# Normalisation in a two-layer PEER trunk: a full-width inverse root instead of a spread diagonal, and a final norm over three engines

## The chip, the cores and the metric

The kernel runs on one core of one Trainium2 chip. Its engines are TensorE (PE in the profile, its weight loads PEld), VectorE (DVE), ScalarE (ACT), GpSimd (POOL) and the queue of SyncE (SP), which issues most transfers. The metric is the device time of one execution in microseconds, lower is better. Inputs and outputs are float32.

## The reference, cut to what matters

```python
def rmsnorm(x, g):
    y = xf * lax.rsqrt(jnp.mean(xf * xf, axis=-1, keepdims=True) + EPS)
    return (y * g.astype(jnp.float32)).astype(x.dtype)
def modulate(h, shift, scale):
    return h * (1.0 + scale[:, None, :]) + shift[:, None, :]
...
for i in range(DEPTH):                       # 2 layers, 256 tokens, 1024 channels
    h = modulate(rmsnorm(x, norm1_g[i]), sh1, sc1)
    y = short_conv_mixer(...) if i % N_MIXERS == 0 else pool_mixer(...)
    x = x + g1[:, None, :] * y
    h = modulate(rmsnorm(x, norm2_g[i]), sh2, sc2)
    x = x + g2[:, None, :] * peer_ffn(h, ...)
return rmsnorm(x, final_g)
```

There are five norms: two in each layer and the final one. `peer_ffn` picks 16 of 16384 experts for each of 8 heads and token; the kernel computes it densely, over all 128x128 experts, with a gate that is zero for the experts not picked.

## The kernel before

The residual X is kept transposed: 128 partitions hold channels, in DC = 8 blocks of T = 256 tokens each. Weights come as tiles of 128x1024 (512 KB) through a ring of four: SP loads a tile (`raw`), ScalarE rounds it to fp32r (`high`, line 461), VectorE takes the rest (`low`, line 725, in `slot` and `rest_of`), TensorE multiplies high x high, high x low and low x high (`three`, line 1382; `side_by_side`, line 1399). All orders are written out by hand, engine by engine, with semaphores between them. VectorE's `slot(n)` makes the low part of the tile three ahead.

A norm k (0 to 4) goes like this. ScalarE squares the eight blocks. TensorE sums them over the channels in `token_sums`: for each half of 128 tokens the squares are the weights and one column of ones is streamed, so that the sums of 128 tokens stand in one column of `gp[:, 0, 0:2]`. ScalarE takes the root of these two columns (`sd`, line 500), VectorE the reciprocal (`rstd`, line 777) and multiplies the identity by each column (`diag`, line 780). TensorE multiplies the diagonals by ones (`spread`, line 1339), which puts the inverse root of every token into every partition, in `gp[:, 0, T:2T]`. VectorE then forms block by block X times weight times inverse root (`scaled`, line 803); for norms 0 to 3 ScalarE adds the shift and rounds (`mov_h`, line 513), VectorE takes the rest (`rest`, line 809), and TensorE's `first_two` (line 1356) multiplies the first two weight tiles with it. `keep_warm(n)` issues n matmuls on zeros (line 1313) while TensorE has nothing else. In the final norm `scaled` writes the result, and SP sends it out two blocks at a time (line 405).

Besides its own work VectorE has other duties inside a norm: in norm 0 the modulation products `head_mod` (lines 745, 746) ahead of and behind the reciprocal and `rest_of(0)` ahead of `scaled`; in norms 0 to 3 the weight `gs` (line 789); in norm 2 `finish_mod` and a `rest_of` of one tile.

The second half of PEER (`down`) has 128 tiles a layer. For each, VectorE makes the rest of the activations (`low_weight`, line 1199) and multiplies the gates in (`weigh_first`, line 1079). The gates of the second 128 tokens are scattered by TensorE: VectorE builds one-hot tables (`hots`, lines 1055 to 1061, `hot1_ready`), TensorE multiplies them (`scatter`, line 1518), VectorE multiplies the activations by the result (`weigh`, line 1073). `two_sets` is two `weigh` and two `hots`. In `down` TensorE scatters two sets behind tile 1 of each eight tiles, and VectorE's `two_sets` stands behind tile j with j % 8 == 2. The twelve matmuls of a `down` tile are on line 1569.

## Time and profile before

| | us |
|---|---|
| median of three runs | 1831.64 (1829.47 to 1831.69) |
| the profiled execution | 1831.79, its span 1830.0 |
| PE busy, matmul | 1798.5 (98% of the span) |
| DVE busy | 1465.8 (80%) |
| ACT busy | 927.5 (51%) |
| POOL busy | 547.7 (30%) |
| DMA | 404.34 MB, 221 GB/s over the span |

The table is section 1 of the page and the times of the runs. A share of busy time is a mean over very different stages: around a norm TensorE has little to do and waits for a chain of short instructions on four engines, elsewhere it is hardly ever idle.

### The profile page before, as it was taken

Reading aid. Unit: us, or ns where it says so; the run is one execution under the profiler, and the core shown is the slowest. Engines: PE = TensorE matmul, PEld = TensorE weight load, DVE = VectorE, ACT = ScalarE, POOL = GpSimd, SP = SyncE. Lnnn points to the kernel's source line nnn. Section 1 sums busy time; section 2 is a strip of 40 time slices with the busy share of each in tenths; the row PEclk is TensorE's granted clock in tenths of the full one; section 3 lists DMA queues with packets and bytes.
Section 4 is the critical chain, followed back from the end, with each engine's and each line's share of the span. In section 5 each row is a group of like instructions: output and inputs, shape, how many; then the busy total and the mean of one; then the engine's idle time right before and its main releaser. Section 6 shows DMA issues by size and latency. Waiting matters only on the chain.

```text
span 1830.0 us, 35724 instructions
## 1 busy us (share of the span) xinstructions
PE 1798.5 (98%) x12373; PEld 1625.9 (89%) x12373; DVE 1465.8 (80%) x2754; ACT 927.5 (51%) x1441; POOL 547.7 (30%) x393
## 2 busy tenths in 40 slices
PE   6999999999999999999999999999999999999998
PEld 6998999999888888888889999999988888888887
DVE  7997689997787888788878768999777788875555
ACT  3344455555555444444555546555555544445543
POOL 1000037778862111000000002777787521110000
PEclk9999999999999999999999999999999999999999
DMA  8898779767665766788845745766766677665552
GB/s 318 323 346 304 263 253 248 194 173 185 183 162 176 241 229 224 276 334 315 316 153 194 260 157 163 194 172 184 186 176 169 173 248 224 225 232 189 191 194 92
DMA packets 148974, 404.34 MB, mean 221 GB/s; under 512 B 50592, under 2 KB 50976, under 8 KB 148256
## 3 DMA queue, kind: packets, MB, share of 16 engines
q1 hardware_dynamic: 105456, 384.21, 59.7%
q0 software_dynamic: 43008, 16.93, 8.5%
q10 hardware_dynamic: 432, 2.23, 0.3%
q8 instruction: 40, 0.66, 0.1%
q14 instruction: 38, 0.31, 0.1%
HBM read 383.25 MB, written 20.05 MB: 220 GB/s over the span
## 4 chain that ended last, share of the span: by engine, by line
PE 94%; DVE 4%; DMA 1%; ACT 1%; issue 0%; SPq 0%; DVEq 0%; ACTq 0%
PE acc L1569 37%; PE ps L1382 31%; PE ps L1399 8%; PE acc L1399 5%; PE ps L1402 4%; PE gp L1518 3%; PE acc L1402 2%; PE ps L1356 1%; DVE acts L746 1%; DVE low L725 1%; PE gp L1507 1%; PE gp L1296 1%; DMA acts<-w_mod 1%; DVE acts L1151 0%; DVE acts L803 0%
## 5 line engine op out<-in xcount | busy, mean ns | idle before, releaser
L725 DVE TENSOR_TENSOR low<-raw,high 128x1024 fp32r<-128x1024 f32 x596 | 726.7, 1221 | 265.0 <-ACT high L461 256.9
L461 ACT ACTIVATE high<-raw 128x1024 fp32r<-128x1024 f32 x593 | 626.5, 1057 | 414.6 <-PE acc L1569 336.2
L426 POOL DMA_INDIRECT table<-added x256 | 473.7, 1851 | 768.1 <-DVE added L944 628.1
L1569 PE MATMUL acc<-high,mov 128*128 128x512 f32 x2048 | 637.2, 390 | 1.6 <-DVE mov L1199 1.4
L1382 PE MATMUL ps<-mov,high 128*128 128x256 f32 x3296 | 600.0, 285 | 1.8 <-DVE acts L1110 1.4
L1382 PEld LDWEIGHTS ps<-mov,high 128*128 128x128 f32 x3296 | 517.3, 193 | 2.3 <-DVE low L725 1.5
L1382 PE MATMUL ps<-mov,low 128*128 128x256 f32 x1648 | 468.2, 284 | 0.0
L1569 PEld LDWEIGHTS acc<-high,mov 128*128 128x128 f32 x2048 | 384.5, 188 | 83.3 <-issue 2.6
L1569 PE MATMUL acc<-low,mov 128*128 128x512 f32 x1024 | 398.4, 389 | 0.0
L1382 PEld LDWEIGHTS ps<-mov,low 128*128 128x128 f32 x1648 | 318.1, 193 | 0.0
L1569 PEld LDWEIGHTS acc<-low,mov 128*128 128x128 f32 x1024 | 192.3, 188 | 38.8
L595 ACT ACTIVATE acts<-ps 128x256 f32<-128x256 f32 x160 | 61.2, 382 | 196.8 <-PE ps L1382 192.1
L1399 PE MATMUL ps<-mov,high 128*128 128x512 f32 x592 | 149.1, 394 | 0.0
L438 POOL DMA_DIRECT2D mov<-table x96 | 51.7, 539 | 250.5 <-DVE acts L1079 226.1
L1399 PEld LDWEIGHTS ps<-mov,high 128*128 128x128 f32 x592 | 106.3, 189 | 19.3
L746 DVE SCALAR_TENSOR_TENSOR acts<-acts,cact 128x1024 f32<-128x1024 f32 x86 | 110.0, 1279 | 4.5 <-DMA acts<-w_mod 4.0
L1199 DVE TENSOR_TENSOR mov<-acts,mov 128x256 fp32r<-128x256 f32 x256 | 106.5, 418 | 2.3 <-ACT mov L648 2.3
L648 ACT ACTIVATE mov<-acts 128x256 fp32r (+1 forms) x256 | 101.8, 400 | 12.0 <-DVE acts L1079 12.0
L1399 PE MATMUL acc<-mov,high 128*128 128x512 f32 x384 | 97.0, 394 | 0.0
L1402 PEld LDWEIGHTS ps<-mov,low 128*128 128x128 f32 x592 | 80.7, 190 | 5.9
L476 ACT ACTIVATE acts<-ps 128x256 f32 (+1 forms) x76 | 29.3, 386 | 106.1 <-PE ps L1402 101.5
L1402 PE MATMUL ps<-mov,low 128*128 128x256 f32 x592 | 82.5, 282 | 0.0
(139 smaller groups left out, 1387.5 us busy)
## 6 DMA issues: line engine op xcount, KB each, us to landing
raw<-up SPq DMA_DIRECT2D x256, 512.0 KB
raw<-down SPq DMA_DIRECT2D x256, 512.0 KB
acts<-w_mod SPq DMA_DIRECT2D x84, 512.0 KB, 5.1
raw<-query SPq DMA_DIRECT2D x32, 512.0 KB
table<-hot SPq DMA_DIRECT2D x32, 512.0 KB, 6.5
raw<-conv_in SPq DMA_DIRECT2D x24, 512.0 KB
mov<-table POOLq DMA_DIRECT2D x96, 128.0 KB, 3.8
acts<-w_mod SPq DMA_DIRECT2D x6, 1024.0 KB, 15.4
```

Of the source, the lines that this page charges most:

```text
L426: nc.gpsimd.indirect_dma_start(table[layer], bass.IndirectOffsetOnAxis(ap=DEST[:, col:col + 1], axis=0), GT0[:, col:col + 1], None, comput ...
L461: nc.scalar.activation(flat(high[s]), tile_row(s), ACT.Copy).then_inc(high_ready, 1)
L595: nc.scalar.activation(A[:, bass.ds(i * (RING * T) + (first + s) * T, T)], ps[:, s % 2, 0:T], ACT.Gelu).then_inc(evac_act, 1)
L648: nc.scalar.activation(mov_h[:, s], A[:, bass.ds(g * T, T)] if not isinstance(g, int) else A[:, g * T:(g + 1) * T], ACT.Copy).then_inc(wh_ ...
L725: nc.vector.tensor_tensor(flat(low[n % RING]), tile_row(n % RING), flat(high[n % RING]).bitcast(F32), ALU.subtract).then_inc(low_ready, 1)
L746: return nc.vector.scalar_tensor_tensor(macc[:, m], tile, c, macc[:, m], ALU.mult, ALU.add)
L1199: nc.vector.tensor_tensor(mov_l[:, s], A[:, g * T:(g + 1) * T], mov_h[:, s].bitcast(F32), ALU.subtract).then_inc(wl_ready, 1)
L1382: ins = nc.tensor.matmul(dst, w[s][:, c], m[:, mv], start=(first and n == 0), stop=(last and n == 2), skip_group_check=skip)
L1399: nc.tensor.matmul(b, high[s][:, c], flat(mov[:, c]), start=(c == 0), stop=(c == DC - 1), skip_group_check=True)
L1402: ins = nc.tensor.matmul(b[:, 0:T], low[s][:, c], mov_h[:, c], start=False, stop=(c == DC - 1), skip_group_check=True)
L1518: ins = nc.tensor.matmul(gp[:, u, j * HALF:(j + 1) * HALF], hot2[:, u, j // 2, :, j % 2], hot1[:, u, j // 2, n, :, j % 2], start=(n == 0), ...
L1569: ins = nc.tensor.matmul(acc[:, b, :], w[:, s, tok], flat(v[s])[:, cols], start=(opening and n == 0), stop=(closing and n == 2), skip_grou ...
```

## The change

All five norms lose the diagonal and the spread. `token_sums` now takes ones (128x128) as weights and streams the 256 columns of squares, so that the sum over channels of every token appears in every partition at once, in `gp[:, 0, T:2T]`. Root and reciprocal are then taken of 128x256 elements, in `sd` in SBUF, and `scaled` reads `sd` where it read PSUM.

In the final norm VectorE scales six blocks. ScalarE multiplies blocks 6 and 7 of X by the weights and GpSimd multiplies those by the inverse root; SP's last transfer waits for GpSimd.

Besides that: in norm 0 `rest_of(0)` and the taking over of the shift stand behind the second `scaled` block (before: ahead of the first and behind the fourth); norms 1 and 3 have `keep_warm(17)` in place of 12 ahead of the spread and 13 behind it (norm 2 keeps its 4 and 13, now in one row); in the first eight `down` tiles the scatter stands behind tile 2 and `two_sets` behind tile 3, each one tile later.

```diff
@@ gpsimd, at its end
+            pool.wait_ge(inverse, 1)
+            for c in (DC - 2, DC - 1):
+                pool.wait_ge(final_g, c - (DC - 2) + 1)
+                y = A[:, B0 + c * T:B0 + (c + 1) * T]
+                nc.gpsimd.tensor_tensor(y, y, sd, ALU.mult).then_inc(pool_scaled, 1)
@@ sync
             for n in range(4):
-                sp.wait_ge(xr_done, 4 * DC + 2 * n + 2)
+                if n < 3:
+                    sp.wait_ge(xr_done, 4 * DC + 2 * n + 2)
+                else:
+                    sp.wait_ge(pool_scaled, 2)
@@ scalar, norm(k)
-                nc.scalar.activation(sd, gp[:, 0, 0:TC], ACT.Sqrt, bias=eps[:, 0:1],
+                nc.scalar.activation(sd, gp[:, 0, T:2 * T], ACT.Sqrt, bias=eps[:, 0:1],
                                      scale=1.0 / D).then_inc(sd_done, 1)
                 if k == 4:
+                    for c in (DC - 2, DC - 1):
+                        nc.scalar.activation(A[:, B0 + c * T:B0 + (c + 1) * T], X[:, c], ACT.Copy,
+                                             scale=sm[:, C_FG + c:C_FG + c + 1]).then_inc(final_g, 1)
                     return
@@ vector, norm(k)
-                link(nc.vector.reciprocal(rstd, sd))
-
-                for tc in range(TC):
-                    nc.vector.tensor_scalar(diag[:, tc], eye, rstd[:, tc:tc + 1], None, ALU.mult
-                                            ).then_inc(diag_done, 1)
+                link(nc.vector.reciprocal(sd, sd))
+                if k == 4:
+                    dve.sem_inc(inverse, 1)
...
-                if k == 0:
-                    rest_of(0)
...
-                dve.wait_ge(spread_done, k + 1)
...
-                    nc.vector.scalar_tensor_tensor(dst, X[:, c], weight[:, c:c + 1], gp[:, 0, T:2 * T], ALU.mult,
+                    nc.vector.scalar_tensor_tensor(dst, X[:, c], weight[:, c:c + 1], sd, ALU.mult,
                                                    ALU.mult).then_inc(xr_done, 1)
...
-                for c in range(DC):
-                    if k == 0 and c == DC // 2:
+                for c in range(DC if k < 4 else DC - 2):
+                    if k == 0 and c == 2:
+                        rest_of(0)
                         shift_last()
                     scaled(c)
@@ vector, down
-                    if j % 8 == 2:
+                    if j % 8 == (2 if j >= 8 else 3):
                         two_sets(1, j // 8 * 2)
@@ tensor
             def token_sums(src, first, last):
-                for tc in range(TC):
-                    ins = nc.tensor.matmul(gp[:, 0, tc:tc + 1], src[:, tc * P:(tc + 1) * P], ones[:, 0:1],
-                                           start=(first and tc == 0), stop=last, skip_group_check=True)
+                ins = nc.tensor.matmul(gp[:, 0, T:2 * T], ones[:], src, start=first, stop=last,
+                                       skip_group_check=True)
...
-                spread(2 * layer)
...
-                keep_warm(12)
-                spread(2 * layer + 1)
-                keep_warm(13)
+                keep_warm(17)
...
                             down_tile(0, s, 8, s == 0)
-                            if s == 1:
+                            if s == 2:
                                 scatter(1, 0, 0, 2)
                                 scatter(1, 0, 1, 2)
...
-            spread(4)
```

On VectorE the head of the program, norm 0, reads as follows before the change (the reciprocal is of `sd`, `low<-raw,high` is `rest_of`):

```order
L777 RECIPROCAL acts<-acts 128x2
L780 TENSOR_SCALAR acts<-sm,acts 128x128 x2
L745 TENSOR_SCALAR acts<-acts,cact 128x1024
L746 SCALAR_TENSOR_TENSOR acts<-acts,cact 128x1024 x7
L766 TENSOR_TENSOR mod<-gp,sm 128x8
L789 SCALAR_TENSOR_TENSOR gs<-mod,sm 128x8
L725 TENSOR_TENSOR low<-raw,high 128x1024
L803 SCALAR_TENSOR_TENSOR acts<-acts,gs,gp 128x256 x4
L766 TENSOR_TENSOR mod<-gp,sm 128x8
L803 SCALAR_TENSOR_TENSOR acts<-acts,gs,gp 128x256 x4
```

And so with the change:

```order
L789 RECIPROCAL acts<-acts 128x256
L757 TENSOR_SCALAR acts<-acts,cact 128x1024
L758 SCALAR_TENSOR_TENSOR acts<-acts,cact 128x1024 x7
L778 TENSOR_TENSOR mod<-gp,sm 128x8
L799 SCALAR_TENSOR_TENSOR gs<-mod,sm 128x8
L810 SCALAR_TENSOR_TENSOR acts<-acts,gs 128x256 x2
L737 TENSOR_TENSOR low<-raw,high 128x1024
L778 TENSOR_TENSOR mod<-gp,sm 128x8
L810 SCALAR_TENSOR_TENSOR acts<-acts,gs 128x256 x6
```

The two 128x128 products are gone, the reciprocal has 256 columns in place of 2, and the tile's rest has moved behind two blocks.

On TensorE the norm ahead of layer 1's query projection (norm 3) reads before the change (`gp` is the PSUM bank of the statistics, `zeros` the keep-warm matmuls):

```order
L1318 MATMUL gp<-ones,acts 128x1 x4
L1313 MATMUL acc<-zeros 128x128 x12
L1339 MATMUL gp<-acts,ones 128x128 x2
L1313 MATMUL acc<-zeros 128x128 x13
L1356 MATMUL ps<-mov,high 128x256
```

And with the change:

```order
L1326 MATMUL gp<-acts,ones 128x256 x2
L1321 MATMUL acc<-zeros 128x128 x17
L1356 MATMUL ps<-mov,high 128x256
```

Four one-column products have become two of 256 columns, and nothing of TensorE's stands between the statistics and the first weights but keep-warm matmuls.

## Rows read from the trace of the kernel before

**Rows 1.** The page: busy time of TensorE, chain that ended last, by engine.
```profile
PE 1798.5 (98%) x12373; PEld 1625.9 (89%) x12373; DVE 1465.8 (80%) x2754; ACT 927.5 (51%) x1441; POOL 547.7 (30%) x393
PE 94%; DVE 4%; DMA 1%; ACT 1%; issue 0%; SPq 0%; DVEq 0%; ACTq 0%
```
**Rows 2.** Waits of TensorE: line, waited for, us in total, times, longest.
```profile
PE gp L1518 <- DVE hot L1061: 2.8, 3, 1.1
```
**Rows 3.** Groups by line: reciprocals and a product of 8 columns; busy us, mean ns.
```profile
L734 DVE RECIPROCAL ctmp<-ctmp 128x8 f32<-128x8 f32 x1 | 0.2, 203 | 0.0
L777 DVE RECIPROCAL acts<-acts 128x2 f32<-128x2 f32 x5 | 0.8, 166 | 5.2 <-ACT acts L500 5.1
L926 DVE RECIPROCAL acts<-acts 128x2 f32<-128x2 f32 x16 | 2.3, 146 | 0.0
L735 DVE TENSOR_TENSOR cact<-ctmp,sm 128x8 f32<-128x8 f32 x1 | 0.2, 167 | 0.0
```
**Rows 4.** One line's durations: ScalarE from PSUM, 256 columns; ns min/median/max.
```profile
L595 ACT ACTIVATE acts<-ps x160: 366/384/387, 194.5 to 1306.1; 128x256 f32<-128x256 f32 x160
```
**Rows 5.** Chain that ended last around norm 3: start us, us, what.
```profile
1017.04 0.62 PE gp L1318 x4
...
1017.69 0.27 ACT acts L500
...
1017.98 0.17 DVE acts L777
...
1020.83 6.61 PE ps L1356 x48
```
**Rows 6.** Timeline of the same norm: start us, us, engine, line, op.
```profile
1019.55 3.22 DVE L803 SCALAR_TENSOR_TENSOR acts<-acts,gs,gp 128x256 f32<-128x256 f32 x8 [0.81 <-PE gp L1339]
```
**Rows 7.** Timeline of norm 1.
```profile
141.47 0.17 DVE L777 RECIPROCAL acts<-acts 128x2 f32<-128x2 f32 x1 [1.09 <-ACT acts L500]
...
143.34 3.22 DVE L803 SCALAR_TENSOR_TENSOR acts<-acts,gs,gp 128x256 f32<-128x256 f32 x8 [1.11 <-PE gp L1339]
```
**Rows 8.** Chain that ended last around norm 2.
```profile
950.22 0.48 DVE acts L780 x2
...
951.09 1.23 DVE low L725
952.31 0.40 DVE acts L803
```
**Rows 9.** Timeline of norm 0, and the first matmul behind `first_two`.
```profile
21.65 0.48 DVE L780 TENSOR_SCALAR acts<-sm,acts 128x128 f32<-128x128 f32 x2
...
44.86 0.47 PE L1382 MATMUL ps<-mov,high 128*128 128x256 f32 x2 [1.37 <-DVE acts L1110]
```
**Rows 10.** Timeline of the final norm.
```profile
1819.60 2.30 PE L1318 MATMUL gp<-ones,acts 128*128 128x1 f32 x16 [0.59 <-ACT acts L488]
...
1822.29 0.17 DVE L777 RECIPROCAL acts<-acts 128x2 f32<-128x2 f32 x1 [2.03 <-ACT acts L500]
...
1824.19 3.22 DVE L803 SCALAR_TENSOR_TENSOR acts<-acts,sm,gp 128x256 f32<-128x256 f32 x8 [1.22 <-PE gp L1339]
1825.10 2.68 SPq L405 DMA_DIRECT2D out<-acts  x4
```
**Rows 11.** Timeline of GpSimd at the start: a memset of 1024 columns.
```profile
4.64 0.95 POOL L416 MEMSET hot<- 128x1024 f32 x1
```
**Rows 12.** Timeline: full float32 products of 128 columns, eight records.
```profile
214.93 1.05 PE L1507 MATMUL gp<-acts 128*128 128x128 f32 x8
```
**Rows 13.** Stretch 1018.9 to 1022.3: busy us PE, PEld, DVE, ACT, POOL; granted clock; DMA.
```profile
1018.90:1022.30 3.40, 3.40 (x24) 3.15 (x23) 2.75 (x8) 2.17 (x6) 0.00 (x0) 0.50 0.89 370
```
**Rows 14.** Timeline of layer 0's first down tiles: a scatter, a later activation rest.
```profile
587.10 0.90 PE L1518 MATMUL gp<-hot 128*128 128x64 bf16 x24 [0.91 <-DVE hot L1061]
...
600.13 0.41 DVE L1199 TENSOR_TENSOR mov<-acts,mov 128x256 fp32r<-128x256 f32 x1
```
**Rows 15.** Chain that ended last, late in the last tile: ten matmuls of a down tile.
```profile
1814.80 2.28 PE acc L1569 x10
```

More of the change, by code:

```diff
@@ L166, in program @@
         sq = part(SQ0, DC * T).rearrange("p (c t) -> p c t", c=DC)
-        sd = part(10240, TC)
-        rstd = part(10240 + TC, TC)
         total = part(10240 + 3 * T, T)
-        diag = part(10240 + 2 * TC, T).rearrange("p (c t) -> p c t", c=TC)
+        sd = part(10240, T)
         vp = part(B0, 2 * (T + 2)).rearrange("p (s t) -> p s t", s=2)
@@ L238, in program @@
         warmed = sem("warmed")
+        final_g, inverse, pool_scaled = sem("final_g"), sem("inverse"), sem("pool_scaled")
         sq_done, stat_done, sd_done = sem("sq_done"), sem("stat_done"), sem("sd_done")
@@ L256, in program @@
         step = sem("step")
-        diag_done, spread_done = sem("diag_done"), sem("spread_done")
         total_done, half_done = sem("total_done"), sem("half_done")
@@ L1333, in total_sums @@
                 square_sums(k, DC - 1, DC)
-            def spread(k):
-                for tc in range(TC):
-                    pe.wait_ge(diag_done, TC * k + tc + 1)
-                    ins = nc.tensor.matmul(gp[:, 0, T + tc * P:T + (tc + 1) * P], ones[:], diag[:, tc],
-                                           start=True, stop=True)
-                ins.then_inc(spread_done, 1)
             moved = [0]
```

## The prediction

> **What bounds the kernel now.** I read the page first. TensorE is busy for 98% of the span, and the chain that ended last lies on it for 94% and on VectorE for 4% [rows 1]. So hardly anything can be won inside the long weight loops, and only two kinds of place are left. The first is the five norms, where the chain leaves TensorE for a run of short instructions. The second is single waits: TensorE's list of waits has one that this change touches, the scatter's matmuls waiting for VectorE's one-hot tables, 2.8 us in three waits [rows 2]. I then read the chain and the timeline of each norm, from the statistics to the first scaled block, since every microsecond between these two delays the first weights by as much.
>
> Take norm 3. The last sums run from 1017.04 for 0.62 us, the root starts at 1017.69, the reciprocal at 1017.98 [rows 5], the first scaled block at 1019.55 [rows 6]: 1.57 us from reciprocal to scaling, which the diagonals, the spread and its hand-overs fill. In norm 1 the same distance is 143.34 - 141.47 = 1.87 us [rows 7], in the final norm 1824.19 - 1822.29 = 1.90 us [rows 10]. In norms 0 and 2 it is different: VectorE's own work is the chain there, diagonals, `gs` and the tile's rest one behind the other, and the spread is hidden behind it [rows 8].
>
> **The price on which all hangs** is the reciprocal of 256 columns. The trace has none. It has three small ones: 2 columns in 166 ns (this chain) and in 146 ns (line 926), 8 columns in 203 ns, while an ordinary product of 8 columns takes 167 ns [rows 3]. So six more columns cost 37 ns, 6.2 ns each; and the 8-column form is longer than an ordinary instruction of its size, which hardly feels 8 columns. Taken at its word that is 0.166 + 254 x 0.0062 = 1.73 us. The lower bound is a plain pass over 256 columns, 3.22 / 8 = 0.40 us [rows 6]. The upper one takes the 146 ns form as the base: 9.5 ns a column, 2.56 us. I take 1.73, because the 8-column row is the only one that can show a slope. It is one single instruction of 203 ns, so this may be wrong, and both ends stay in the range.
>
> The Trainium skill, page "VectorE: DVE Perf Modes", section "The DVE is not a fixed-function vector unit", says that the reciprocal is an iterative divide with a repeat count of 8. If that means eight cycles a column at its 0.96 GHz, 256 columns are an estimated 2.1 us, and the sum below would be 2.0 us higher. If the repeats are spread over the slices of the pipeline, a column costs one cycle, and the rival "cheap reciprocal" holds. Rows 3 lie on the side of the first.
>
> **Sum, part by part,** against the profiled execution, 1831.79 us (the three runs have a median of 1831.64).
>
> The root is taken of 256 columns out of PSUM: such an instruction takes 0.38 us [rows 4] instead of 0.27 [rows 5], +0.12 in every norm where it is on the chain.
>
> The sums: per block there were four records of one column, there will be two with 256 columns of full float32. Eight records of 128 such columns take 1.05 us [rows 12], 0.13 each, so two of 256 take about 0.5 us against 0.62 for the last block now [rows 5]. I book nothing for norms 1 to 3. In the final norm sixteen records take 2.30 us [rows 10] and eight long ones some 2.1: -0.2.
>
> Norm 0. The root is long done there. VectorE loses 0.17 + 0.48 [rows 3, 9] and gains 1.73: +1.1. The moved `rest_of(0)` lets the first blocks go earlier, but VectorE's total up to the next tile is the same, and TensorE's first matmul behind `first_two` waits 1.37 us for VectorE [rows 9]. I book the move at 0; what hides it is exactly this wait. The +1.1 reaches TensorE in full.
>
> Norm 1. Behind the reciprocal only `gs` is left, priced as an 8-column instruction [rows 3], 0.17 with 0.06 of gaps: 0.12 + 1.73 + 0.23 = 2.08 against 1.87: +0.2.
>
> Norm 2. VectorE is the chain: +0.12 + 1.73 - 0.65 = +1.2. The tile's rest, 1.23 us [rows 8], stays ahead of the blocks and hides nothing any more.
>
> Norm 3. 2.08 against 1.57: +0.5.
>
> Final norm. 0.12 + 1.73 + 0.05 = 1.90 against 1.90: 0, and -0.2 from the sums.
>
> Together the norms give 1.1 + 0.2 + 1.2 + 0.5 - 0.2 = **+2.8 us**.
>
> The split of the final norm. VectorE scales six blocks instead of eight, 2 x 0.40 = 0.8 us less. ScalarE's two products (0.38 each, rows 4) fit under the reciprocal. GpSimd has no row for a product. Its memset of 1024 columns takes 0.95 us [rows 11], 0.24 per 256 columns for one stream; with two inputs and one output I bound a product by 0.24 and 0.72, both blocks by 0.5 and 1.4, and even that is shorter than VectorE's 6 x 0.40 = 2.4. The last transfer is then queued behind the third on SP: four issues stretch over 2.68 us, three of the distances being 0.8 [rows 10], so an issue is 0.3. Net **-0.5 us**.
>
> The scatter. TensorE waits 2.0 us in layer 0 (1.1 and 0.9) and 0.8 in layer 1 [rows 2, 14]. One down tile is 12 x 0.228 = 2.74 us of TensorE [rows 15], longer than these waits, so both tables are ready when the scatter comes. What is late next is VectorE. Its `two_sets` ends when it did, but TensorE is 2 us earlier. In layer 0 tile 1 ends at 587.10 - 0.91 - 0.90 - 1.1 = 584.2; tile 2, two scatters (1.7) and tiles 3 to 6 bring tile 7 to 584.2 + 2.7 + 1.7 + 11.0 = 599.6, while its activation rest ends at 600.13 + 0.41 = 600.5 [rows 14]: 0.9 us is given back. In layer 1 TensorE stands 1.1 us later against VectorE, so tile 7 finds all ready. 2.0 - 0.9 + 0.8: **-1.9 us**.
>
> The clock. Behind norm 3 the granted clock was 0.50, the lower of the two levels, from 1018.9 to 1022.3 [rows 13], and the first weights started at 1020.83 [rows 5]: 1.5 us of them at half speed, 0.7 lost. With the weights 0.5 us later and fewer keep-warm matmuls the lower level can come later and lie fully on the weights, or not come at all, since the longer sums keep TensorE busier ahead of it. The ends are -1.5 and +3.5 over all norms; I take **+0.5 us**.
>
> Sum: 2.8 - 0.5 - 1.9 + 0.5 = +0.9, so **1832.7 us**, no change that can be measured. (About 0.2%, 3.7 us, is what a measurement of this kernel can tell from none.)
>
> **Rivals.**
>
> *Cheap reciprocal*, 0.40 us in place of 1.73. For it: one odd instruction is thin evidence. Against it: rows 3. Five times 1.33 is 6.7 us less, and the weights start earlier, so the clock term turns from +0.5 to -0.5. 1832.7 - 6.7 - 1.0 = 1825.0 us, faster.
>
> *VectorE and GpSimd get in each other's way at the end.* `scaled` used to read one operand from PSUM; now both come from SBUF, at the moment when GpSimd reads two as well. If the two take turns, the end comes 6 x 0.40 + 2 x 0.72 = 3.8 us behind the reciprocal instead of 3.2: +0.6 in place of -0.5, 1833.8 us. No row shows the two engines computing at once. Here the Trainium skill speaks against the change: the page "SBUF — State Buffer", section "SBUF: two separate sides", says that GpSimd and VectorE share a port pair under an exclusive lock, held for the whole instruction, when VectorE has two SBUF inputs and GpSimd reads SBUF. By that rule this rival holds, and no run so far can show it.
>
> *The clock takes it, slower.* A reciprocal of 1.7 us or more leaves TensorE with nothing between its keep-warm matmuls and the first weights. If a stretch at the lower level like that of rows 13 lies wholly on the weights behind norms 1 and 3, each costs 1.7 us; that is 3.4 instead of the 0.5 booked. 1832.7 + 2.9 = 1835.6, with the taking of turns 1836.7 us. The same time comes out if the reciprocal takes 2.56 us: 5 x 0.83 = 4.2 more, 1836.9 us. It decides from the point where first weights that now start at 1020.8 start some 0.5 us later; a reciprocal below 1.2 us excludes it.
>
> **Chances.** Forecast 0.35; taking turns with nothing else changed 0.20; slower by clock or a longer reciprocal 0.20; cheap reciprocal 0.25. The first two lie within 0.2% of 1831.64 (1828.0 to 1835.3) but for their tails. Faster 0.24, same 0.56, slower 0.20. The range has to take in the cheap reciprocal and nearly all of the slower case: 1824.5 to 1836.8 us. The forecast's own range, with taking turns, is 1830.5 to 1835.
>
> **What would show it.** In the changed kernel's rows: a reciprocal of 128x256 near 1.7 us (cheap: under 0.5); in norm 3 some 2.1 us from reciprocal to first block (cheap: 0.8); no scatter matmul waiting for the one-hot tables, and one wait of about 0.9 us at a tile of layer 0 some 15 us after the scatter; in the final norm GpSimd's two products between 0.25 and 0.72 us each, and VectorE's six blocks 0.40 apart (taking turns: gaps between them, or GpSimd's products much longer). The forecast is wrong if the reciprocal is, in proportion to five times its error; the rest of the sum is at most 2 us off by my bounds.

## The result and the profile after

The changed kernel takes 1835.7 us (median of 13 runs, 1833.72 to 1838.96), the kernel before, measured beside it, 1830.96 us (13 runs, 1827.0 to 1833.79). The ratio is 1.0029 with a 95% interval of 1.0022 to 1.0036: the change makes the kernel slower by 0.29%, about 5.3 us (4.7 by the two medians). That is inside the stated range (1824.5 to 1836.8) but outside the forecast's own (1830.5 to 1835), and of the three signs it is the one that was given the smallest chance.

The profiled execution of after took 1835.13 us, its span is 1833.4 us, 3.4 more than before. The profiled execution of before was 0.8 us above that kernel's median and the one of after 0.6 us below its own, so this pair of traces shows less than the times do. What the pair hides comes out when more traces are laid beside it, below.

Where the 3.4 us are is seen by laying the same instruction of both traces side by side. Each row below starts where the one above ends; "booked" is what the prediction had for it, without its +0.5 for the clock.

| from the row above to | before, us | after, us | difference in this piece | booked |
|---|---|---|---|---|
| first scores leave PSUM, layer 0 (norms 0, 1) | 195.40 | 197.25 | +1.9 | +1.3 |
| first output of the experts leaves PSUM, layer 0 (scatter) | 938.17 | 937.79 | -2.2 | -1.1 |
| first residual of layer 1's mixer (norm 2) | 995.90 | 997.71 | +2.2 | +1.2 |
| first scores, layer 1 (norm 3) | 1070.57 | 1072.67 | +0.3 | +0.5 |
| first output of the experts, layer 1 (scatter) | 1810.09 | 1811.32 | -0.9 | -0.8 |
| root of the final norm (its sums) | 1821.93 | 1822.86 | -0.3 | -0.2 |
| end of the span (reciprocal, scaling, output) | 1830.0 | 1833.4 | +2.5 | -0.5 |

The last row is where this pair is furthest from the forecast: 3.0 us. The scatter gave 1.2 us more than booked, the norms cost 1.4 us more (0.9 beyond the clock term).

First the price on which the prediction said all hangs. One line's durations in the trace of after (ns min/median/max, first and last start), the reciprocal that answers to [rows 3] and the root:

```profile
L789 DVE RECIPROCAL acts<-acts x5: 1752/1753/1753, 21.2 to 1823.4; 128x256 f32<-128x256 f32 x5
L508 ACT ACTIVATE acts<-gp,eps x5: 474/474/475, 16.6 to 1822.9; 128x256 f32<-128x256 f32 x5
```

The reciprocal is 1.753 us where 1.73 was read off [rows 3]. The root is 0.47 us, not 0.38.

Norm 3 in the timeline of after (start us, us, engine, line; in brackets the idle time before and who ended it), against [rows 5] and [rows 6]:

```profile
1018.85 0.70 PE L1326 MATMUL gp<-acts,ones 128*128 128x256 f32 x2 [0.39 <-ACT acts L552]
1019.17 1.15 PEld L1321 LDWEIGHTS acc<-zeros 128*128 128x128 bf16 x17
...
1019.59 0.47 ACT L508 ACTIVATE acts<-gp,eps 128x256 f32<-128x256 f32 x1 [0.79 <-PE gp L1326]
1020.10 1.75 DVE L789 RECIPROCAL acts<-acts 128x256 f32<-128x256 f32 x1 [1.75 <-ACT acts L508]
1021.88 0.17 DVE L799 SCALAR_TENSOR_TENSOR gs<-mod,sm 128x8 f32<-128x8 f32 x1
1022.09 3.26 DVE L810 SCALAR_TENSOR_TENSOR acts<-acts,gs 128x256 f32<-128x256 f32 x8
1022.66 3.31 ACT L525 ACTIVATE mov<-acts,mod 128x256 fp32r<-128x256 f32 x8 [2.60 <-DVE acts L810]
...
1023.32 0.36 PE L1356 MATMUL ps<-mov,high 128*128 128x256 f32 x1 [2.82 <-ACT mov L525]
```

From reciprocal to first block it is 1.99 us, the some 2.1 that the prediction asked for. TensorE now stands idle for 2.82 us ahead of its first weights. And norm 2, where VectorE's own work is the chain [rows 8]:

```profile
949.90 1.75 DVE L789 RECIPROCAL acts<-acts 128x256 f32<-128x256 f32 x1 [0.80 <-ACT acts L508]
951.69 0.24 DVE L778 TENSOR_TENSOR mod<-gp,sm 128x8 f32<-128x8 f32 x2
951.96 0.17 DVE L799 SCALAR_TENSOR_TENSOR gs<-mod,sm 128x8 f32<-128x8 f32 x1
952.16 1.22 DVE L737 TENSOR_TENSOR low<-raw,high 128x1024 fp32r<-128x1024 f32 x1
953.31 2.06 DVE L810 SCALAR_TENSOR_TENSOR acts<-acts,gs 128x256 f32<-128x256 f32 x5
```

Now the end of the program, the timeline of the final norm of after, against [rows 10]:

```profile
1822.86 0.47 ACT L508 ACTIVATE acts<-gp,eps 128x256 f32<-128x256 f32 x1 [0.91 <-PE gp L1326]
1823.23 0.90 ACT L513 ACTIVATE acts<-acts,sm 128x256 f32<-128x256 f32 x2
1823.44 1.75 DVE L789 RECIPROCAL acts<-acts 128x256 f32<-128x256 f32 x1 [1.93 <-ACT acts L508]
1825.33 1.58 POOL L459 TENSOR_TENSOR acts<-acts 128x256 f32<-128x256 f32 x2 [198.83 <-DVEq L791]
1825.34 3.44 DVE L810 SCALAR_TENSOR_TENSOR acts<-acts,sm 128x256 f32<-128x256 f32 x6
1827.22 2.42 SPq L407 DMA_DIRECT2D out<-acts  x4
```

VectorE's six blocks take 3.44 us; eight took 3.22 before. And all of that is over at 1829.6 us, while the span ends at 1833.4. What stands there is no compute instruction and in none of the rows of the prediction. The trace has closing instructions behind each engine's program, all under line 102. Those of after for GpSimd, and the first one of SP behind its wait for the output transfers:

```profile
L102 POOLq DRAIN  x1: 7888/7888/7888, 1825.3 to 1825.3; - x1
...
L102 SPq COMPARE_BRANCH  x1: 38/38/38, 1831.6 to 1831.6; - x1
```

and the trace of before:

```profile
L102 POOLq DRAIN  x1: 6672/6672/6672, 1624.8 to 1624.8; - x1
...
L102 SPq COMPARE_BRANCH  x1: 38/38/38, 1829.6 to 1829.6; - x1
```

GpSimd's closing DRAIN (its record starts together with GpSimd's last work) lasts until 1825.3 + 7.9 = 1833.2 us, 6.3 us beyond GpSimd's last product (1825.33 + 1.58 = 1826.91), and 1.6 us beyond SP. Before the change it was about as long (6.7 us), but GpSimd's last work was 200 us from the end, and nobody waited for it.

### The profile page after: what moved, and what is told of

Read it like the earlier page. It is cut to its first block, busy times and chain, and to the rows that moved or that the text cites. A ratio compares the mean times of both kernels' runs of the same rounds, so it can differ in the third digit from the quotient of the medians.

```text
span 1833.4 us, 35559 instructions
## 1 busy us (share of the span) xinstructions
PE 1787.9 (98%) x12293; PEld 1613.5 (88%) x12293; DVE 1470.5 (80%) x2742; ACT 929.0 (51%) x1443; POOL 552.5 (30%) x395
## 4 chain that ended last, share of the span: by engine, by line
PE 89%; DVE 6%; DMA 2%; issue 1%; ACT 1%; SPq 0%; DVEq 0%; ACTq 0%
PE acc L1566 38%; PE ps L1382 27%; PE ps L1399 7%; PE acc L1399 5%; PE ps L1402 4%; PE gp L1515 3%; PE acc L1402 2%; DVE acts L758 2%; DVE low L737 2%; DMA acts<-w_mod 2%; PE ps L1356 1%; PE gp L1504 1%; DMA raw<-conv_in 1%; PE gp L1304 1%; DVE acts L789 0%
```

## The experiments

There were two theories of the last 2.5 us. **Theory D**: GpSimd's closing DRAIN needs about 6.3 us behind its last instruction, whichever that is, and now ends last. **Theory T**: VectorE and GpSimd take turns. Besides these the sizes of the other terms were to be settled. Each run was timed beside the kernel before, and runs that were not timed side by side are compared by their ratios to it: one and the same kernel measured 1834.7 us as e1 and 1833.04 us as e12, so bare medians of different occasions tell little.

### GpSimd touched at the end, and a little earlier

e4 is the kernel before with one column set by GpSimd behind the final norm's scaling; nothing needs it.

```diff
@@ gpsimd, at its end
+            pool.wait_ge(xr_done, 4 * DC + DC)
+            nc.gpsimd.memset(warm[:], 0.0)
```

> The kernel before with one instruction more: GpSimd sets one column of an unused tile to zero after VectorE's last scaled block (1827.4 in the profile). Nothing waits for it but the end of the program. Theory: what costs at the end is the closing drain of GpSimd, some 6.3 us from its last instruction whatever that is; before, it ran from 1624.8 for 6.7 us and cost nothing. It would then end at 1827.5 + 6.3 = 1833.8 instead of 1829.8: +4 us. Rival (the long drain belongs to the two products): the drain is short, and the time that of the kernel before, +0 to +0.3 us.

Measured: 1834.28 us (8 runs) against 1829.96 (22 runs), ratio 1.0028 (1.0018 to 1.0038): an instruction of 0.10 us costs 5 us (3.3 to 7.0 with the interval), where 4 were expected. The timeline of e4:

```profile
1826.49 0.10 POOL L454 MEMSET warm<- 128x1 f32 x1 [202.78 <-DVE acts L806]
```

Its closing instructions on GpSimd and SP:

```profile
L102 POOLq DRAIN  x1: 6360/6360/6360, 1826.5 to 1826.5; - x1
...
L102 SPq COMPARE_BRANCH  x1: 38/38/38, 1828.6 to 1828.6; - x1
```

SP's end is 7.7 us behind the root, as before; the DRAIN ends at 1832.9, 6.3 us behind the memset, and the span at 1833.1. So the DRAIN does set the end, it ends 6.3 us behind one column set as it does behind two products, and it alone adds 4.1 us to the span (root to end 12.15 us, 8.07 before).

e9 is the same touch 5.3 us earlier with respect to SP's end (7.4 us ahead of it instead of 2.1): it waits for the final root.

```diff
@@ gpsimd, at its end
+            pool.wait_ge(sd_done, 5)
+            nc.gpsimd.memset(warm[:], 0.0)
```

> The kernel before with one GpSimd memset of one column, placed about 4 us earlier than in e4: it waits until the final norm's sum of squares is there, near 1822 us, ahead of the scaling. Theory (GpSimd's closing DRAIN lasts some 6.3 us behind its last instruction and sets the end only if it ends behind SyncE's last wait): the DRAIN ends near 1822.3 + 6.3 = 1828.6, before SyncE's own end near 1829.6, so the median stays within 1 us of the kernel before. Rival (any late GpSimd instruction costs some 4 us, whatever its distance from the end): about +4 us as in e4.

Measured: 1830.78 us (10 runs) against 1829.68 (21 runs), ratio 1.0007 (0.9998 to 1.0017), so +1.1 us a little over the 1 us that was allowed for, with zero inside the interval; the rival's 4 us are outside it. The trace is clearer; the same two closing instructions in e9:

```profile
L102 POOLq DRAIN  x1: 6362/6362/6362, 1819.7 to 1819.7; - x1
...
L102 SPq COMPARE_BRANCH  x1: 38/38/38, 1827.1 to 1827.1; - x1
```

The DRAIN ends at 1826.1, SP at 1827.1, and from the root (1819.36) to the span's end (1827.4) it is 8.04 us, as before. Theory D stands: a GpSimd instruction that ended 7.3 us ahead of SP's end left the tail as it was, one that ended 2.0 us ahead made it 4.1 us longer. That the limit lies at 6.3 us is worked out from the DRAIN's length; no run was made near it.

### The final norm's split taken back

e1 and e12 are one kernel: the change with all eight blocks scaled by VectorE, so without GpSimd and ScalarE's two products.

```diff
-                if n < 3:
-                    sp.wait_ge(xr_done, 4 * DC + 2 * n + 2)
-                else:
-                    sp.wait_ge(pool_scaled, 2)
+                sp.wait_ge(xr_done, 4 * DC + 2 * n + 2)
...
-                nc.gpsimd.tensor_tensor(y, y, sd, ALU.mult).then_inc(pool_scaled, 1)
...
-                for c in range(DC if k < 4 else DC - 2):
+                for c in range(DC):
```

> The changed kernel with one part undone: in the final norm VectorE scales all eight blocks (reading the inverse root from SBUF), ScalarE and GpSimd do nothing there, the last transfer waits for VectorE. Theory: the changed kernel's trace ends with a closing drain of GpSimd that runs until 1833.2, 6.3 us behind its last product (1826.96), while the output had landed by 1831.7; and VectorE's first two blocks took 1.00 and 0.94 us against 0.47 for the others. Without GpSimd the eight blocks take 3.2 us behind the reciprocal, the last transfer is issued about 0.5 us earlier, and the drain lies far back, so the end comes 2.0 us earlier: about 2 us under the changed kernel, so +2.5 us against the kernel before. Rival (the split is free or a gain, the loss is all in the norms): the time stays as it is or grows by 0.5 us.

Measured: 1834.7 us (8 runs) against 1829.96, ratio 1.0023 (1.0013 to 1.0034). Beside the change's 1.0029, measured on another occasion, that decides nothing, though in the trace root to end was back at 8.1 us. So both kernels were run side by side, the change itself as e11:

> The changed kernel itself, unaltered, beside e12 on the same chip, because what GpSimd's part in the final norm costs was seen in traces (2.4 us in the tail) and not in the times of separate calls. Theory: root to span's end again 10.5 us, GpSimd's closing DRAIN ends last, near 7.9 us long, and the median lies 2.4 us above e12's. Rival (the 2.4 us of the tail are paid by something else in the same kernel, the clock behind the norms above all): the medians differ by less than 1 us. The difference is to be read from the two medians of this call.

> The kernel of e1 unaltered (the change with all eight blocks of the final norm on VectorE), beside e11 on the same chip. Theory: root to span's end 8.1 us, SyncE ends last, and the median 2.4 us under e11's. Rival: less than 1 us under it.

Measured: e11 1835.24 us (6 runs, ratio 1.0032), e12 1833.04 us (11 runs, ratio 1.0019), 2.2 us apart. Ten of the eleven runs of e12 (1832.58 to 1833.96) lie under the fastest of e11 (1834.24). The closing instructions of e11:

```profile
L102 POOLq DRAIN  x1: 7887/7887/7887, 1825.5 to 1825.5; - x1
...
L102 SPq COMPARE_BRANCH  x1: 38/38/38, 1831.9 to 1831.9; - x1
```

and those of e12, where GpSimd's last work is as far from the end as before:

```profile
L102 POOLq DRAIN  x1: 6672/6672/6672, 1627.3 to 1627.3; - x1
...
L102 SPq COMPARE_BRANCH  x1: 38/38/38, 1831.9 to 1831.9; - x1
```

Root to span's end: 10.5 us in e11 (1823.09 to 1833.6), 8.2 in e12 (1824.12 to 1832.3). The expected 2.4 us are 2.3 in the trace and 2.2 in the times. So the split costs a little less than half of the loss: without it the ratio is 1.0019 (1.001 to 1.0028), still above one, with it 1.0032 (1.0019 to 1.0044). The traces of e1 and e12 also show what differs between two executions of one kernel: the first scores of layer 0 leave PSUM at 199.47 us in e1 and at 197.41 in e12.

### Who takes turns with whom

In e6 VectorE's reciprocal of the final norm is written to PSUM, and its six blocks read it there, so that only one of their large inputs lies in SBUF. GpSimd is left as it was and multiplies by what stands in SBUF, the root and not its inverse; the last two blocks of the output lack the reciprocal.

```diff
-                link(nc.vector.reciprocal(sd, sd))
+                inv = sd if k < 4 else gp[:, 0, T:2 * T]
+                link(nc.vector.reciprocal(inv, sd))
...
-                    nc.vector.scalar_tensor_tensor(dst, X[:, c], weight[:, c:c + 1], sd, ALU.mult,
+                    nc.vector.scalar_tensor_tensor(dst, X[:, c], weight[:, c:c + 1], inv, ALU.mult,
```

> The changed kernel, except that in the final norm the reciprocal is written to PSUM and VectorE's six blocks read it there, one operand from SBUF instead of two; GpSimd multiplies blocks 6 and 7 by the root instead of its inverse, so these two blocks of the output are left uninverted. Theory (two SBUF inputs of VectorE and GpSimd take turns): VectorE's first two blocks take 0.47 us like the others instead of 1.00 and 0.94, the six take 2.4 us in all instead of 3.44, and GpSimd's products 0.7 us or less. Rival (the first two blocks are slow for another reason, such as the hand-over behind the reciprocal): they stay near 1 us.

Measured: one run, 1835.61 us, so only its trace is used. The final norm's blocks of after, one line's durations over growing stretches (the first block; blocks three to six; GpSimd's first and second):

```profile
L810 DVE SCALAR_TENSOR_TENSOR acts<-acts,sm x1: 998/998/998, 1825.3 to 1825.3; 128x256 f32<-128x256 f32 x1
...
L810 DVE SCALAR_TENSOR_TENSOR acts<-acts,sm x4: 471/472/472, 1827.1 to 1828.3; 128x256 f32<-128x256 f32 x4
...
L459 POOL TENSOR_TENSOR acts<-acts x1: 720/720/720, 1825.3 to 1825.3; 128x256 f32<-128x256 f32 x1
...
L459 POOL TENSOR_TENSOR acts<-acts x1: 897/897/897, 1826.0 to 1826.0; 128x256 f32<-128x256 f32 x1
```

and those of e6:

```profile
L811 DVE SCALAR_TENSOR_TENSOR acts<-acts,sm,gp x6: 472/472/479, 1826.0 to 1828.0; 128x256 f32<-128x256 f32 x6
...
L459 POOL TENSOR_TENSOR acts<-acts x2: 714/716/719, 1826.0 to 1826.7; 128x256 f32<-128x256 f32 x2
```

In after VectorE's first two blocks take 1.00 and 0.94 us and the four behind them 0.47; GpSimd's second product, which began while VectorE had its turn, takes 0.90 instead of 0.72. In e6 none is prolonged: six blocks in 2.44 us instead of 3.44. And in e12, where both inputs come from SBUF but GpSimd does nothing, eight blocks take 3.26 us, again 0.40 apart. Theory T is shown too, and it needs both: VectorE with two inputs from SBUF, and GpSimd at work. The Trainium skill's exclusive lock (page "SBUF — State Buffer", section "SBUF: two separate sides"), which the prediction had as a rival, says the same of this pair: whichever starts first holds the port pair for its whole instruction. The trace agrees: VectorE's first block, started with GpSimd's first product, took 0.53 us longer, and with one input from PSUM nothing did.

But e6's span is not shorter: root to end 10.4 us (1823.52 to 1833.9) against 10.5. SP ends 7.8 us behind the root (8.7 in after), and the DRAIN is there as it was (1826.0 + 7.7 = 1833.7), because GpSimd began when it did. So the turns cost SP 1.0 us, and the DRAIN covers it. GpSimd's two blocks were done 4.1 us behind the root in after, ahead of VectorE's fifth and sixth (5.9), but SP issues them last; sending them earlier was not tried.

### The reciprocal's whole price

e5 takes the reciprocal of two columns only; the other 254 stay without it, so the output leaves that step out.

```diff
-                link(nc.vector.reciprocal(sd, sd))
+                link(nc.vector.reciprocal(sd[:, 0:2], sd[:, 0:2]))
```

> The changed kernel with the reciprocal taken of the first two columns of the root only; the other 254 stay uninverted, so the output leaves that part of the computation out. It measures the reciprocal's width by itself. Theory: each of the five falls from 1.75 to about 0.17 us; norms 0 and 2, where VectorE is the chain, get 1.6 us back each, norms 1, 3 and the final one about 1.6 less what the clock takes or gives: -6 to -8 us against the changed kernel, -1.5 to -3.5 us against the kernel before. Rival (the loss is the clock's and the tail's, and the reciprocal is hidden in part): not more than -3 us against the changed kernel.

Measured: 1826.44 us (12 runs), ratio 0.9978 (0.9969 to 0.9987). Against the change's 1.0029 that is 9.3 us less, with both intervals some 7 to 11, where 6 to 8 were expected. Four reciprocals that are 1.59 us shorter (1.753 to 0.166) and 1.2 us at the end, where the DRAIN still binds (root to end 9.3 us instead of 10.5), make 7.6; the rest is within the interval and partly the clock (below). TensorE's wait for the first weights' input shows it as well (list of waits: us, times, longest). In after:

```profile
PE ps L1356 <- ACT mov L525: 8.6, 3, 3.7
```

and in e5:

```profile
PE ps L1356 <- ACT mov L525: 4.1, 3, 2.1
```

4.5 us over three norms, 1.5 each: the reciprocal reaches TensorE nearly in full. Had it been cheap, the kernel would have been faster, as that rival said, though by less than its 6.7 us: even this reciprocal of 0.17 us gives 4.0 (0.9978).

### The scatter, both ways

e2 gives the kernel before the change's new places of scatter and `two_sets`; e3 gives the changed kernel the old ones.

```diff
@@ e2; e3 is the reverse, in the changed kernel
-                    if j % 8 == 2:
+                    if j % 8 == (2 if j >= 8 else 3):
...
-                            if s == 1:
+                            if s == 2:
```

> The kernel before with one part of the change alone: in the first eight down tiles the scatter stands behind tile 2 and the two sets behind tile 3. Theory: TensorE's waits for the one-hot tables (2.8 us) go, 0.9 us come back at tile 7 of layer 0, so -1.9 us or a little more; in the trace no scatter matmul waits for VectorE. In the changed kernel the two stretches between the gates' transposes and the end of down were 2.3 and 0.9 us shorter than before, so up to -3.2 us. Rival (the wait only moves to tile 7 and the work is bound by VectorE there): within 0.5 us of the kernel before.

> The changed kernel with the scatter and the two sets put back behind tile 1 and tile j % 8 == 2. Theory: +1.9 to +3.2 us over the changed kernel, so +6.5 to +8 us against the kernel before, which is then what the norms and the final split cost together. Rival (the shift gained nothing): equal to the changed kernel.

Measured: e2 1828.69 us (11 runs), ratio 0.9995 (0.9986 to 1.0004); e3 1837.82 us (5 runs), ratio 1.0047 (1.0033 to 1.006) against the change's 1.0029. So -0.9 us one way and -3.3 the other, both vague: the first can't tell the theory's -1.9 from the rival's 0. The rows are sharper. The list of waits of e3 has, for the tables:

```profile
PE gp L1515 <- DVE hot L1069: 1.6, 2, 0.8
```

and that of e4, another kernel with the old order:

```profile
PE gp L1521 <- DVE hot L1064: 1.7, 2, 0.9
```

Neither e2 nor after has such a row. So the move removes 1.6 us of waits as a rule, and not the 2.8 of [rows 2]. By the two scatter rows of the table above it is 1.8 us between e9, another trace with the old order, and after (741.51 and 739.47 against 740.54 and 738.65), and 2.2 between e4 and after. In the trace of before layer 0 had two waits, and the reason stands a few instructions ahead of them in VectorE's timeline:

```profile
582.01 0.43 DVE L1079 TENSOR_TENSOR acts<-acts,mov 128x256 f32<-128x256 f32 x1 [1.31 <-DMA mov<-table]
```

A transfer of the gates came 1.31 us late in that execution (0.23 in e4, not at all in e9), VectorE built the tables late, and TensorE waited 1.1 us more than usual. The 0.9 us that the prediction had given back at tile 7 were worked out from the same late rows; in after and in e2 TensorE has no wait at all there.

### The clock behind the norms

e7 is the change with so many more keep-warm matmuls that TensorE has something until the first weights.

```diff
-                    keep_warm(13)
+                    keep_warm(46)
...
-                keep_warm(17)
+                keep_warm(50)
```

> The changed kernel with 50 keep-warm matmuls instead of 17 in norms 1, 2 and 3, enough to fill the time up to the first weights. Theory (clock term): the granted clock is at its lower level less behind the norms, by up to 1.7 us of lost weight time at each of norms 1 and 3: -1 to -2.5 us against the changed kernel. Rival (keep-warm matmuls that run at the lower level delay the first weights, or the clock falls anyway): same time or up to 1 us more.

Measured: 1833.62 us (12 runs), ratio 1.0023 (1.0014 to 1.0031). The change has 1.0029 (1.0022 to 1.0036): about 1.1 us better, which is not resolved. The granted clock over a stretch around norm 2 (stretch, length, busy us of PE, PEld, DVE, ACT, POOL, granted clock, DMA share, GB/s), first in after:

```profile
946.00:962.00 16.00, 12.27 (x85) 11.79 (x84) 14.75 (x29) 6.31 (x14) 0.00 (x0) 0.79 0.30 99
```

and in e7:

```profile
946.00:962.00 16.00, 14.11 (x124) 13.48 (x124) 14.51 (x29) 7.71 (x18) 0.00 (x0) 0.89 0.31 99
```

Around norm 3, in after:

```profile
1014.00:1034.00 20.00, 16.79 (x124) 15.05 (x124) 16.33 (x30) 12.01 (x21) 0.00 (x0) 1.00 0.54 193
```

and in e12:

```profile
1014.00:1034.00 20.00, 16.79 (x119) 15.43 (x118) 15.34 (x28) 10.86 (x20) 0.00 (x0) 0.91 0.52 195
```

After norm 2 a part of the weights ran at the lower level (1.2 GHz) in after (0.79 on the mean), half as long in e7. Behind norm 3 there was no such part in after, e11 and e7, but one in e12, whose norm 3 is the same code. It cost e12 1.2 us: from the first residual to the first scores of layer 1 it took 997.68 to 1073.88, 76.2 us, and in e11 997.91 to 1072.87, 75.0. The kernel before does the same: 74.7 us in before, 74.0 in e4 and e9, where the clock behind norm 3 was 1.00. And e1, the same kernel as e12, takes 75.0. So a single trace can't carry the clock term.

All traces together can. The clock shows in the time that `first_two` takes, from the start of its first matmul to the start of its last (granted clock over that stretch in brackets), us:

| trace | norm 1 | norm 2 | norm 3 | sum |
|---|---|---|---|---|
| before | 7.4 (0.75) | 7.1 (0.96) | 6.4 (0.89) | 20.9 |
| e4 | 5.9 (0.99) | 7.1 (0.86) | 5.9 (1.00) | 18.9 |
| e9 | 5.9 (1.00) | 7.0 (0.84) | 5.9 (1.00) | 18.9 |
| after | 7.2 (0.77) | 8.2 (0.67) | 5.9 (1.00) | 21.3 |
| e11 | 8.3 (0.66) | 8.3 (0.66) | 5.9 (1.00) | 22.5 |
| e12 | 7.2 (0.77) | 8.0 (0.68) | 7.2 (0.77) | 22.4 |
| e7 | 5.8 (1.00) | 7.2 (0.77) | 5.9 (1.00) | 18.9 |

Norm 1 in e9 and in e11, one line's durations (ns min/median/max, first and last start):

```profile
L1359 PE MATMUL ps<-mov,high x32: 274/283/387, 145.6 to 151.5; 128*128 128x256 f32 x32
...
L1356 PE MATMUL ps<-mov,high x32: 278/283/553, 145.6 to 153.9; 128*128 128x256 f32 x32
```

The other traces with the norms of before have 20.1, 19.3 and 19.8 (e2, e8, e10), the others with the changed norms 22.6, 21.7 and 22.7 (e1, e3, e6). Six against six, the changed norms cost these matmuls 2.5 us more on the mean (22.2 against 19.7), and no trace of one kind reaches the other's range. The pair compared at the start shows only 0.5 of it (20.9 and 21.3), since before is the slowest of its kind and after the fastest. In e7, which fills TensorE's idle time, it is gone.

### A version that is faster than both

e8 takes from the change what showed a gain: the kernel before with the scatter's new places, and in norm 0 `rest_of(0)` and the taking over of the shift behind the second block.

```diff
@@ vector, norm(0), beside the diff of e2
-                if k == 0:
-                    rest_of(0)
...
-                    if k == 0 and c == DC // 2:
+                    if k == 0 and c == 2:
+                        rest_of(0)
                         shift_last()
```

> The kernel before with the later scatter and, besides, norm 0's tile rest and shift behind the second scaled block. Theory: the move in norm 0 is worth 0, since VectorE has the same work up to the copy for which TensorE waits there, so it equals the kernel with the later scatter alone (-1.3 us against the kernel before). Rival: the earlier start of the first weights (some 0.6 us) comes through: -1.9 us.

Measured: 1827.42 us (10 runs), ratio 0.999 (0.9981 to 1.0), so 1.8 us less than the kernel before, with a ratio of one at the edge of the interval. That is 0.9 less than e2 by the ratios, which their intervals do not resolve; the first scores of layer 0 come at 193.40 us in e8, 194.61 in e2, but at 194.93 in e10, which has the same norm 0 as e8. That the move in norm 0 gains anything is not shown.

e10 adds to e8 a split of the final norm that leaves GpSimd out: ScalarE multiplies all eight blocks by the weights, VectorE multiplies by the inverse root out of PSUM.

```diff
@@ scalar, norm(4): two blocks ahead of the root, six behind it
+                        nc.scalar.activation(A[:, B0 + c * T:B0 + (c + 1) * T], X[:, c], ACT.Copy,
+                                             scale=sm[:, C_FG + c:C_FG + c + 1]).then_inc(final_g, 1)
@@ vector, scaled(c) in norm(4)
+                        dve.wait_ge(final_g, c + 1)
+                        nc.vector.tensor_tensor(y, y, gp[:, 0, T:2 * T], ALU.mult).then_inc(xr_done, 1)
```

> The kernel before with the two reordered scatter pieces of e8 and, in the final norm, ScalarE multiplying the blocks of X by the norm's weights (two ahead of the root, six behind it, each ahead of VectorE's block), so that VectorE multiplies two operands instead of three, one of them in PSUM; GpSimd has no part in it. Theory: VectorE's blocks come 0.34 us apart where they were 0.40, the tail from root to the span's end shrinks from 8.1 to about 7.6 us, and the median is about 2.5 us under the kernel before (e8 was 1.9 to 2 us under). Rival: ScalarE's six products behind the root run late or share SBUF with VectorE's and the tail is no shorter than 8.1 us: then the same as e8.

Measured: 1827.84 us (11 runs) against 1829.68 (21 runs), ratio 0.9989 (0.998 to 0.9998), so 2.0 us less than the kernel before, where 2.5 were expected. Its timeline:

```profile
1818.61 0.26 ACT L508 ACTIVATE acts<-gp,eps 128x2 f32<-128x2 f32 x1
1818.77 2.49 ACT L502 ACTIVATE acts<-acts,sm 128x256 f32<-128x256 f32 x6
...
1820.77 2.74 DVE L812 TENSOR_TENSOR acts<-acts,gp 128x256 f32<-128x256 f32 x8 [1.12 <-PE gp L1352]
1821.56 2.32 SPq L406 DMA_DIRECT2D out<-acts  x4
```

Eight blocks in 2.74 us instead of 3.22, none prolonged by ScalarE, and root to end 7.6 us (1818.61 to 1826.2) instead of 8.1, as expected. Whether it beats e8 the times do not tell.

## Why the prediction missed

**The reciprocal**, on which the answer was said to hang, was right: 1.73 booked, 1.753 measured, from one row of eight columns. The cheap rival fell with it. The 2.1 us that the prediction estimated from a page of the Trainium skill ("VectorE: DVE Perf Modes"; the repeat count of 8 stands there in the section "Walkthrough: the 8-slice pipeline in each mode") were too much: measured are 1.753 us.

**The root** was 0.1 us too cheap: a plain copy out of PSUM [rows 4] was taken for a root, which takes 0.47 us. The distance from root to reciprocal rose by 0.2, not 0.12.

**The norms** together cost 1.9 + 2.2 + 0.3 = 4.4 us up to layer 1's scores in the first pair of traces, where 3.0 and 0.5 for the clock were booked. In norm 2 the first block comes 15.5 us behind the first output of the experts (937.79 to 953.31) instead of 14.1 (938.17 to 952.23 before): 1.5 us where 1.2 was booked. The 0.7 us more until the residual go by the clock: e7, with the same 15.5 us, has 58.9 us in this piece against 59.9. In norm 3 the root to the first block rose from 1.86 to 2.50 us. But the 1.86 is itself of an execution at the lower clock; in e4 and e9 it is 1.65, and at equal clock the whole piece is 1.0 us longer (74.0 and 75.0), not 0.3.

**The clock** was booked at +0.5, a guess between -1.5 and +3.5, and is the second term that failed. Three traces on each side (before, e4, e9; after, e11, e6) give for the table's pieces, on the mean, +2.1, -1.5, +2.4, +0.7, -0.9, -0.5 and, with e4's own 4.1 us taken off, +2.4 us. Their mean spans are 1828.8 and 1833.6 us, 4.8 apart, which is what the medians show (4.7). Of the 5.3 us in the norms' three pieces `first_two` has 2.6 (22.2 against 19.5); that leaves 2.7 for the longer chain, against 3.0 booked. So the working of the norms was right, and the clock term 2 us too small.

**The scatter** came out at its size by luck. The late transfer of that one execution made 1.1 of the 2.8 us of waits, and it also moved the row at 600.13 [rows 14], on which the give-back of 0.9 us at tile 7 rested. Neither lasts: 1.6 us of waits remain, and there is no wait at tile 7. The give-back is the step that failed here, and the two errors cancel: -1.9 was booked, and 1.6 to 2.2 are gained.

**The sums** were booked at -0.2, and the first pair has -0.3 there. That proves little: with the old sums that piece takes 11.8 to 12.4 us in before, e4 and e9 and 11.5 in e2.

**The final norm's split** is the step that failed most: -0.5 us booked, +2.5 measured for the piece behind the root, of which 0.2 are the dearer root. The prediction wrote that the last transfer is queued behind the third on SP, and took SP's end for the program's end. In its place the runs show three things. Even undisturbed, six blocks on VectorE bring SP's end no nearer to the root: 7.8 us in e6, 7.7 before. The last transfer is issued only 0.2 us earlier (5.3 us behind the root instead of 5.5, the dearer root taking another 0.2), and landed 2.4 us after its issue instead of 2.2. Taking turns, which was a rival at 0.20, costs SP another 1.0 us (8.7 in after). And GpSimd's closing DRAIN ends 1.4 us later than the span would have ended by SP (8.7 + 0.4 = 9.1, against 10.5). The rival had the mechanism but asked only what it does to VectorE; its 1833.8 us would still have been too low. That a new engine at the end brings its own ending was in none of the cases, though the row of the DRAIN, 6672 ns long, stood in the trace of before, harmless at 1624.8 us.

The measured time lies in the stated range and at the "slower" case (1835.6 to 1836.9 booked, 1835.7 measured), and that is in part luck. The clock's share of that case was right in kind: it booked 2.9 us more than the forecast for it, and 2.1 more are shown, but behind norms 1 and 2 and not 1 and 3. The other part, the 2.4 us by which the tail grew, is GpSimd's at the end, mostly a closing DRAIN that no case had. The prediction's last sentence, that everything but the reciprocal is at most 2 us off, was wrong: with the reciprocal as booked, the split alone was 3 us off.

Open: how much of the single executions' differences ahead of the first scores (194.6 to 195.6 us with the norms of before, 197.3 to 199.5 with the changed ones) is the clock, and what a change of the keep-warm matmuls is worth in the times, where e7's gain of 1.1 us is not resolved.

## What to carry to other kernels

Before giving the last work of a program to an engine that has been idle, look up the closing instruction of that engine in the trace, by its queue and not by its compute: by these traces GpSimd's work would have to end some 6.3 us before the last output transfer has landed, or it sets the end. When VectorE and GpSimd are to share a task out of SBUF, see whether VectorE can take an input from PSUM, and add up their times if not. Where a term depends on the clock, read several executions of one kernel before booking it: a single pair of traces showed 0.5 us of 2.5. And read a wait that a change removes from more than one execution, or look a few instructions ahead of it for a late transfer that made it.

## What the runs showed of the hardware

GpSimd's closing DRAIN ended 6.3 us behind GpSimd's last instruction in after, e4, e5, e6 and e9, whether that was a product of 256 columns or one column set (6.36 us from a memset of 0.10); SP's own took 7 ns. At the lower level of the clock the first two tiles' matmuls behind a norm took up to 8.4 us (0.65, e6) where they take 5.8 at the full one (norm 1 of e7), and executions of one kernel differ in which norm it hits (norm 3: 5.9 in e1, 7.2 in e12). A reciprocal costs 6.2 to 6.3 ns a column (166 ns for 2, 203 for 8, 1753 for 256), over four times an ordinary pass over 256 columns (0.40). GpSimd's product of two 128x256 operands takes 0.72 us alone, and prolongs a simultaneous VectorE instruction with two SBUF inputs from 0.47 to 1.00 us, but not one with an input in PSUM (0.47 to 0.48, e6).
